# A mixture-of-experts trunk layer: the down matrices of 31 experts issued from ScalarE's DMA queue

**Trace summary.** One profiled execution on the slowest core, in us unless ns is written; L12 is line 12 of the kernel. 1 busy time (PEld: TensorE's weight loads), 2 busy tenths in 40 slices (PEclk: granted clock), 3 DMA queues, 4 the chain that ended last, 5 costly groups with the idle time before them and its releaser, 6 DMA issues.

```text
span 1518.7 us, 22119 instructions
## 1 busy us (share of the span) xinstructions
PE 1343.1 (88%) x8510; PEld 714.1 (47%) x8511; DVE 596.3 (39%) x1183; ACT 347.2 (23%) x591; POOL 32.0 (2%) x41
## 2 busy tenths in 40 slices
PE   5999999999999999788888888888889988887885
PEld 4989999566666663232222322322323322223221
DVE  6335444044574443242243234224324422332344
ACT  5332322123453322111111111111211111111113
POOL 1000000000000000000000000000000000000000
PEclk9999999999999989999898888988989989889887
DMA  9454451023353368999999999999989999999994
GB/s 323 132 166 137 161 167 60 10 70 111 92 180 112 132 284 358 411 434 433 430 430 435 432 430 432 434 431 430 433 362 397 432 434 431 432 432 433 431 432 180
DMA packets 69607, 473.91 MB, mean 312 GB/s; under 512 B 9516, under 2 KB 46512, under 8 KB 55680
## 3 DMA queue, kind: packets, MB, share of 16 engines
q1 hardware_dynamic: 68640, 470.85, 76.0%
q0 software_dynamic: 832, 2.48, 0.5%
q10 hardware_dynamic: 96, 0.02, 0.0%
HBM read 469.97 MB, written 3.38 MB: 312 GB/s over the span
## 4 chain that ended last, share of the span: by engine, by line
PE 52%; DMA 41%; DVE 3%; issue 2%; ACT 1%; SPq 0%; DVEq 0%; ACTq 0%
DMA ring<-in_w_down 41%; PE ps L879 11%; PE ps L579 5%; PE ps L580 5%; PE ps L581 5%; PE ps L864 3%; PE ps L640 2%; PE ps L667 2%; PE ps L730 2%; PE ps L731 2%; PE ps L732 2%; PE ps L743 2%; PE ps L841 2%; PE ps L661 1%; PE ps L870 1%
## 5 line engine op out<-in xcount | busy, mean ns | idle before, releaser
L1561 DVE TENSOR_TENSOR hreg<-ps,hreg 128x512 f32<-128x512 f32 (+1 forms) x396 | 239.6, 679 | 290.2 <-PE ps L890 290.2
L864 PE MATMUL ps<-ring,mix 128*32 128x512 f32 x2112 | 281.6, 681 | 30.4 <-DMA ring<-in_w_up 17.9
L879 PE MATMUL ps<-ring,mix 128*32 128x512 f32 x1056 | 166.2, 787 | 60.6 <-DMA ring<-in_w_down 53.1
L890 PE MATMUL ps<-mix 32*128 32x512 f32 (+1 forms) x792 | 156.3, 612 | 26.4 <-ACT mix L1234 25.6
L1191 ACT COPY mix<-ps 128x512 f32<-128x512 f32 x66 | 70.5, 1069 | 448.3 <-PE ps L864 448.3
L864 PEld LDWEIGHTS ps<-ring,mix 128*32 128x32 f32 x2112 | 74.6, 122 | 207.8 <-issue 177.8
L579 PE MATMUL ps<-xT_hi,w_hi 128*128 128x320 f32 (+1 forms) x528 | 165.5, 313 | 4.9 <-DVE w_lo L1299 2.9
L580 PE MATMUL ps<-xT_lo,w_hi 128*128 128x320 f32 (+1 forms) x528 | 164.5, 312 | 0.0
L581 PE MATMUL ps<-xT_hi,w_lo 128*128 128x320 f32 (+1 forms) x528 | 164.4, 311 | 0.0
L1299 DVE TENSOR_TENSOR w_lo<-ring,w_hi 128x1024 fp32r<-128x1024 f32 (+1 forms) x66 | 76.7, 1205 | 105.9 <-ACT w_hi L1006 105.9
L879 PEld LDWEIGHTS ps<-ring,mix 128*32 128x32 f32 x1056 | 40.0, 138 | 160.7 <-issue 103.9
(11 more groups left out here) (259 smaller groups left out, 1187.5 us busy)
## 6 DMA issues: line engine op xcount, KB each, us to landing
ring<-in_w_gate SPq DMA_DIRECT2D x31, 4096.0 KB, 22.1
ring<-in_w_up SPq DMA_DIRECT2D x31, 4096.0 KB, 23.7
ring<-in_w_down SPq DMA_DIRECT2D x31, 4096.0 KB, 23.7
ring<-in_w_in SPq DMA_DIRECT2D x32, 1024.0 KB, 8.2
ring<-in_w_o SPq DMA_DIRECT2D x16, 1024.0 KB, 6.8
hreg<-in_x_prompt SPq DMA_DIRECT2D x4, 1024.0 KB, 6.2
ring<-in_w_up SPq DMA_DIRECT2D x2, 2048.0 KB, 11.6
ring<-in_w_gate SPq DMA_DIRECT2D x2, 2048.0 KB, 8.2
```

The lines of the kernel that those rows point to most:

```text
L864: last = pe.matmul(ps[r:r + B, bank, :], x[:, k % 4, k // 4, :], w[:, k, :], start=k < 4, stop=k >= KC - 4)
L879: last = pe.matmul(ps[B * j:B * (j + 1), 4, :], h[:, c, :], w[:, c, 512 * j:512 * j + 512], start=c == 0, stop=c == 3)
L890: pe.matmul(ps[0:tn, COMB_BANKS[u % 8], :], gates[r, t0:t0 + tn], rows[r, :], start=True, stop=True).then_inc(full_sem, 1)
L1561: dve.tensor_tensor(h, ps[0:tn, COMB_BANKS[u % 8], :], h, ALU.add).then_inc(signal, 1)
```

**Timings so far.**

| what | value |
|---|---|
| median of three runs | 1521.75 us (1521.0 to 1523.71) |
| the profiled execution, its own time | 1520.95 us |
| its span in the profile | 1518.7 us |
| mean granted TensorE clock | 0.925 |
| busy: TensorE, VectorE, ScalarE | 1343.1, 596.3, 347.2 us (88%, 39%, 23%) |
| DMA queue q1 (hardware dynamic) | 470.85 MB, 76.0% of 16 engines' span |
| issue to landing, median of 31: gate, up, down | 22.1, 23.7, 23.7 us |
| chain that ended last | TensorE 52%, DMA 41% (all of it loads of w_down), VectorE 3% |

**Task.**

```python
def expert_block(args):
    rt, rg, e = args                      # rows of tokens, their gates, the expert
    xb = x_pad[rt]
    hb = jax.nn.silu(xb @ w_gate[e]) * (xb @ w_up[e])
    return (hb @ w_down[e]) * rg[:, None]

out = lax.map(expert_block, (row_tok.reshape(n_blocks, MOE_BLOCK), row_gate.reshape(n_blocks, MOE_BLOCK), block_e))
return jax.ops.segment_sum(out.reshape(P, D), row_tok, num_segments=T + 1)[:T]
```

**Change tried.** ScalarE issues the down of expert e (e from 1 to 31) at the head of its own loop over the experts, after the copy of the down's result of expert e - 1. SyncE's loop issues gate and up only. Expert 0's six half-matrix loads stay with SyncE.

```diff
@@ block.sync
             with sp.Fori(1, NE) as e:
                 used = sp.value_load(tables[0:1, 3, bass.ds(e, 1)], min_val=1, max_val=65)
-                for m in range(3):
+                for m in range(2):
                     sp.wait_ge(weights_used, e * 3 + (m + 1 - 3))
                     sp.wait_ge(extra_used[m], used)
-                    w = a[("w_gate", "w_up", "w_down")[m]][0, bass.ds(e, 1)].rearrange("a b c -> (a b) c")
+                    w = a[("w_gate", "w_up")[m]][0, bass.ds(e, 1)].rearrange("a b c -> (a b) c")
                     sp.dma_start(ring[:, 2 * m:2 * m + 2, :].rearrange("p s n -> p (s n)"), rows_of(m, w)).then_inc(slot_full[2 * m], 16)
@@ block.scalar
             expert(0, True)
             with act.Fori(1, NE) as e:
+                used = act.value_load(tables[0:1, 3, bass.ds(e, 1)], min_val=1, max_val=65)
+                act.wait_ge(weights_used, e * 3)
+                act.wait_ge(extra_used[2], used)
+                w = a["w_down"][0, bass.ds(e, 1)].rearrange("a b c -> (a b) c")
+                act.dma_start(ring[:, 4:6, :].rearrange("p s n -> p (s n)"), rows_of(2, w)).then_inc(slot_full[4], 16)
                 expert(e, False)
```

**Effect.** The kernel now needs 0.68% more time.

The changed kernel takes 1533.49 us (median of 4 runs, 1530.32 to 1534.82) against 1522.66 us before (4 runs in the same session, 1521.0 to 1523.71). The ratio is 1.0068, with a 95% interval of 1.0056 to 1.008: about 10.8 us slower. The profiled execution took 1530.32 us, its span is 1528.2 us, 9.5 us over the span before.

What follows compares the result with a forecast made beforehand. The prediction took the 31 looped experts to be bound by their weight stream. The end and the extra block together cost +7 to +12 us, less what phase spares: 1521.8 + 8 = 1530 us, range 1521 to 1540.

Steps and rivals of the forecast that it cites:

- the extra block: One extra block, DMA share 0.93, bound by TensorE: its up lands late, so TensorE comes about 3 to 6 us later.
- the plain experts keep their 29.1 us: Looped experts: three loads of 9.7 us each at 432 GB/s; the stream never empties, so their time stays 29.1 us.
- second sign for the 29.1 us: From the end of one down to the next down: 22.7 us waiting on the load and 5.4 us of matmuls.
- the later issue of the down: Each down issued behind a 0.6 us copy on ScalarE: costs nothing while gate and up are still queued.
- take turns between the queues: The 16 DMA engines alternate between two queues, so down e+1 takes half the bandwidth from gate and up e+1.
- a pattern: Down and up land together in every second expert; in the one between, up lands only 3 us before down.
- the end: After the last load, up (3.7 us) and fold and silu (2.5 us) can lie behind the last byte: 3.5 to 6.3 us.
- The sum: End plus extra block: together +7 to +12 us, less what the queues' phase spares; taken as 1521.8 + 8 = 1530 us.
- the phase of the two queues: An unsized deduction from the +7 to +12 us at the end and the extra block.
- The way to the other side: Two queues fill descriptor gaps, SyncE's served first: the 907 us stream runs 0.5% faster, 4.5 us, giving 1517 us; faster 0.09.

**Why the prediction was right, and where its terms were off.**

The change, the downs of 31 experts issued by ScalarE instead of SyncE, makes the kernel 10.8 us slower (ratio 1.0068, interval 1.0056 to 1.008). The main cause is the order in which the weights land. On one queue they land as they are used: gate, up, down. On two queues the DMA engines serve both, so the down of an expert takes bandwidth from the gate and up that are wanted before it (and at times the next gate from a down). TensorE waited 73.4 us for ups instead of 17.9 us, and 22.0 us for downs instead of 53.1 us. This costs measurable time only where the weight stream isn't the bound: at the one extra block and after the last byte. With 24 of 31 downs still issued by ScalarE, but those of the six experts around the extra block and of the last expert back on SyncE's queue, the kernel took 1521.84 us against 1521.43 us before, ratio 1.0 (0.9989 to 1.0011).

Point by point:

- The prediction said that the plain experts keep their 29.1 us, since some load is always outstanding. They did: 432 GB/s and a DMA share of 1.00 from 700 to 1080 us, before and after. Its second sign for the 29.1 us, 22.7 us of waiting and 5.4 us of matmuls, adds up to 28.1 us from end to end of the last two downs, because the later one ran at a higher clock (5.38 us against 6.35 us for the one before it); from start to start it is 29.1 us (1463.11 to 1492.24 us).
- It said that the later issue of the down, behind a copy on ScalarE, costs nothing. With that delay alone, on one queue, the kernel took 1522.1 us, ratio 1.0003 (0.9993 to 1.0013).
- It expected the engines to take turns between the queues. From 650 to 658 us SyncE's queue moved 1.93 MB and ScalarE's 1.57 MB.
- It worked out a pattern, in which up and down land together in every second expert, and the up 3 us before the down in the others. From 690 to 760 us this wasn't seen. The up's matmuls started, after waits for their load, at 692.68, 723.02 and 752.17 us, and ScalarE's queue moved the last bytes of the down at about 700, 728 and 757 us: the up landed at least 5 us before the down each time. The conclusion drawn from the pattern, ups that land late, held: from 640 to 986 us the chain of waits goes through the up of every expert.
- It put the end at 3.5 to 6.3 us, since the up's matmuls, the fold and the silu can then lie behind the last byte. In the profiled pair the time from the last byte to the last down's start grew by 5.0 us. The up had landed about 4 us before the last byte, but its matmuls took 6.05 us at a lower clock and not the 3.7 us of the sum, while the last down ran at a higher clock, 3.67 us against 5.38 us. The prediction had no term for the clock. Net, the end cost 3.3 us in this pair. With the last down alone put back on SyncE's queue, the kernel took 1527.13 us, ratio 1.0041, so the end cost about 4 us by the ratios (0.27%) and 6.4 us by the medians. With ScalarE issuing only the last eight downs the whole kernel lost 2.1 us (0.3 to 4.1), below the range.
- It put the extra block at the same 3 to 6 us. Putting back the six downs around it, beside the last, brought the ratio from 1.0041 to 1.0: 6.2 us by the ratios, 5.3 us by the medians. In the profiled pair the stream lost 5.9 us there, since the stretch from 1090 to 1200 us ran at 374 instead of 397 GB/s. The reason foreseen was an up that lands late. It did, and TensorE waited 0.95 us for it, where it had not waited before. But TensorE was 5.3 us late already at the down of the expert ahead (1110.38 instead of 1105.12 us). That down had shared the engines with the next gate, which is wanted after it: from 1100 to 1110 us SyncE's queue moved 2.98 MB and ScalarE's 1.34 MB. The prediction had no such step. The matmuls of that expert's up started at 1129.8 us instead of 1126.0 us, 3.8 us later, and took 5.34 us instead of 3.64 us at a lower clock, so that they ended at 1135.2 us instead of 1129.6 us. All three matrices had nearly landed by 1132 us, and the next gate can only be issued when the extra block has used the present one, at 1142.15 us instead of 1136.64 us. Meanwhile the DMA engines had nothing to do: 85 GB/s from 1130 to 1140 us instead of 180.
- The sum took +8 us out of a possible 7 to 12, less for what the phase of the two queues spares. The 10.8 us measured (8.5 to 12.2 by the interval) show nothing spared. Which of the two places was sized too small isn't shown: by the ratios the extra block is the larger with 6.2 us against 4, by the medians the end with 6.4 us against 5.3.
- The way to the other side was that the second queue would fill gaps in the first one's stream. Nothing was there to fill, at 432 GB/s with either number of queues.

What stays open: how the loss of about 10.8 us divides between the extra block and the end, and whether either depends on the phase of the two queues. The loss at the extra block differed between executions (the stream ended 6.2 us later in the changed kernel, 8.8 us later with the last down alone put back), and no kernel had only the downs around the extra block on ScalarE's queue.

**What to carry to other kernels.**

Where one queue is always full and its loads land in the order of use, as here, moving one of three loads to a second queue adds no bandwidth, and it gives up the order: a load wanted later then takes its turns from a load wanted first. As long as the stream is the bound this cost nothing here, however much waiting moves from one matmul to another, so look for the price where it isn't: where compute is longer than the stream for a while, and behind the last byte. If a second queue is wanted for another reason, keep the loads of those places on the first one; here 24 of 31 loads moved at no cost that could be measured (ratio 1.0, 0.9989 to 1.0011).

**What the runs showed of the hardware.**

- TensorE's clock gives back part of such a loss, or takes more. The last up's matmuls, after 4.04 us of waiting, took 6.05 us at a mean granted clock of 0.60, between the levels of 1.2 and 2.4 GHz; the gate matmuls of the same expert, of the same count and shape, took 3.64 us after 0.32 us of waiting. The last down then ran at 1.00 in 3.64 us, where before the change it had waited 1.66 us, and ran at 0.69 in 5.34 us.
- An issue of a 4.19 MB load takes 0.34 us on ScalarE's queue and 0.33 us on SyncE's, so neither engine has an advantage there.
- Two DMA queues with work for the same 16 engines both advance, and add no bandwidth: 1.93 and 1.57 MB in 8 us, and 432 GB/s from 700 to 1080 us with one queue and with two.
